# Hybrid diffusion backbone on one core: how the mixers are entered, how the third one turns its heads, and what its drain holds

### Which function is being tuned?

```python
def rms_norm(x, g):
    y = xf * lax.rsqrt(jnp.mean(xf * xf, axis=-1, keepdims=True) + RMS_EPS)
    return (y * g.astype(jnp.float32)).astype(x.dtype)

def modulate(x, g, shift, scale):
    return rms_norm(x, g) * (1 + scale) + shift
...
    for i in range(DEPTH):
        kind, j = i % N_MIXERS, i // N_MIXERS
        ...
        xp = half_ffn(xp, mp[0], mp[1], mp[2], norm_ff1[i], ff1_w_gu[i], ff1_w_down[i])
        xs = half_ffn(xs, ms[0], ms[1], ms[2], norm_ff1[i], ff1_w_gu[i], ff1_w_down[i])
        hp = modulate(xp, norm_mix[i], mp[3], mp[4])
        hs = modulate(xs, norm_mix[i], ms[3], ms[4])
        ...
        elif kind == 2:
            cq, ckv, kr = mla_compress(hs, c_w_down[j], c_q_lnorm[j], c_kv_lnorm[j])
            q = mla_queries(cq, c_w_uq[j], c_q_norm[j], ang_c)
            k_l, v_l = mla_keys_values(ckv, kr, c_w_ukv[j], c_k_norm[j], ang_c)
            k_c, v_c = mla_keys_values(cache_c_kv[:, j], cache_c_krope[:, j], c_w_ukv[j], c_k_norm[j], None)
            o = block_attention(q, jnp.concatenate([k_l, k_c], axis=1), jnp.concatenate([v_l, v_c], axis=1))
            os_ = merge_heads(o, c_w_o[j])
        ...
        xp = xp + mp[5] * op
        xs = xs + ms[5] * os_
        xp = half_ffn(xp, mp[6], mp[7], mp[8], norm_ff2[i], ff2_w_gu[i], ff2_w_down[i])
        xs = half_ffn(xs, ms[6], ms[7], ms[8], norm_ff2[i], ff2_w_gu[i], ff2_w_down[i])
```

### What does the change do?

The diff has four parts. The turns of the third mixer are made in one piece, and its values step is no longer taken ahead. At a mixer's entry the squares of the last slice are not added into ssq; TensorE sums ssq and these squares into the same banks, and one filler product in place of two stands before that. The mixer's input is signalled separately for the context columns and the latent columns of each slice, on VectorE, ScalarE and TensorE. And the first three products of the third output block, of pair 0, run in the last iteration of the drain.

```diff
-    drain = {..., 18: ([(0, 6)], [(1, 6)])}
+    drain = {..., 18: ([(0, 6)], [(1, 6), (2, 0)])}
...
-            for c in (x_updated, sq_ready, ssq_ready):
+            for c in (x_updated, sq_ready):
                 c.mark(s, KD)
+            ssq_ready.mark(s, KD if stage_kind(s + 1) == "F" else KD - 1)
...
             for c in (xr_ready, h_hi_ready, h_ready):
-                if c is not xr_ready or kind != "F":
+                if kind != "F":
+                    c.mark(s, 2 * KD)
+                elif c is not xr_ready:
                     c.mark(s, KD)
...
+            def mixer_stats(s):
+                pe.wait_ge(ssq_ready.sem, ssq_ready.after(s - 1, KD - 2))
+                for t in range(TT):
+                    pe.matmul(ps[:, t, 0:1], ssq[:, t * P:(t + 1) * P], ones[:, 0:1], start=True, stop=False)
+                pe.wait_ge(sq_ready.sem, sq_ready.after(s - 1, KD - 1))
+                for t in range(TT):
+                    mm = pe.matmul(ps[:, t, 0:1], sq[1][:, t * P:(t + 1) * P], ones[:, 0:1], start=False, stop=True)
+                mm.then_inc(stats_made.sem, 1)
...
                 for k in range(KD):
-                    pe.wait_ge(h_ready.sem, h_ready.after(s, k))
                     for t in range(proj_tiles(kind)):
+                        if t < 2:
+                            pe.wait_ge(h_ready.sem, h_ready.after(s, 2 * k + t))
                         project(s, 0, t, (k,))
...
-            def turn_qk(s, p, half=None):
+            def turn_qk(s, p):
...
-                if half != 1:
-                    pe.wait_ge(qn_ready.sem, qn_ready.after((s, g)))
+                pe.wait_ge(qn_ready.sem, qn_ready.after((s, g)))
...
                 for i, (what, n, w) in enumerate(qkt_types(kind, p)):
-                    if half is not None and i // 2 != half:
-                        continue
...
+                if p == 0 and m == 2:
+                    pe.wait_ge(w_split_hi.sem, w_split_hi.after(s, n))
+                    pe.wait_ge(w_split_lo.sem, w_split_lo.after(s, n))
...
                 if kind != "F":
-                    stay_busy(2, B_WARM)
-                    stats(s)
+                    stay_busy(1, B_WARM)
+                    mixer_stats(s)
                     stay_busy(1, B_WARM)
                     broadcast(s)
...
-                    if b >= 3 and b - 3 not in values_ahead:
+                    if b >= 3:
                         values(s, b - 3)
                     if b % 2 == 1 and b + 1 < BATCHES:
-                        if kind == "C":
-                            turn_qk(s, (b + 1) // 2, 0)
-                            if b >= 3:
-                                values(s, b - 2)
-                                values_ahead.append(b - 2)
-                            turn_qk(s, (b + 1) // 2, 1)
-                        else:
-                            turn_qk(s, (b + 1) // 2)
+                        turn_qk(s, (b + 1) // 2)
...
             def modulated_hi(s, k):
...
-                act.wait_ge(xr_ready.sem, xr_ready.after(s, k))
-                act.activation(h_hi[:, k, 0:P], tmp[k % 2][:, 0:P], ACT.Identity, bias=shift[:, 0:1])
-                act.activation(h_hi[:, k, P:N_TOK], tmp[k % 2][:, P:N_TOK], ACT.Identity,
-                               bias=shift[:, 1:2]).then_inc(h_hi_ready.sem, 1)
+                for c, (i, j) in enumerate(((0, P), (P, N_TOK))):
+                    act.wait_ge(xr_ready.sem, xr_ready.after(s, 2 * k + c))
+                    act.activation(h_hi[:, k, i:j], tmp[k % 2][:, i:j], ACT.Identity,
+                                   bias=shift[:, c:c + 1]).then_inc(h_hi_ready.sem, 1)
...
-                dve.tensor_scalar(msq[:, 0:TT], ps[:, B_NORM, 0:TT], 1.0 / D, RMS_EPS, ALU.mult,
+                sums = ps[:, B_NORM, 0:TT] if stage_kind(s) == "F" else ps[:, 0:TT, 0]
+                dve.tensor_scalar(msq[:, 0:TT], sums, 1.0 / D, RMS_EPS, ALU.mult,
                                   ALU.add).then_inc(ms_ready.sem, 1)
...
+                def by_norm(k):
+                    for c, (i, j) in enumerate(parts):
+                        dve.scalar_tensor_tensor(out=tmp[k % 2][:, i:j], in0=x[:, k, i:j], scalar=m[:, KD + k, c:c + 1],
+                                                 in1=ps[:, B_NORM, i:j], op0=ALU.mult,
+                                                 op1=ALU.mult).then_inc(xr_ready.sem, 1)
+
                 def low(k):
...
+                    for c, (i, j) in enumerate(parts):
+                        dve.wait_ge(h_hi_ready.sem, h_hi_ready.after(s, 2 * k + c))
+                        dve.scalar_tensor_tensor(out=h_lo[:, k, i:j], in0=tmp[k % 2][:, i:j], scalar=m[:, k, c:c + 1],
+                                                 in1=h_hi[:, k, i:j], op0=ALU.add,
+                                                 op1=ALU.subtract).then_inc(h_ready.sem, 1)
...
+                by_norm(0)
+                by_norm(1)
+                for k in range(2, KD):
+                    low(k - 2)
+                    dve.wait_ge(h_ready.sem, h_ready.after(s, 2 * k - 3))
+                    by_norm(k)
...
-                add_squares(s, m, par)
+                if m < DN_STEPS - 1 or stage_kind(s + 1) == "F":
+                    add_squares(s, m, par)
```

More of the change, by code:

```diff
@@ L181, in ahead @@
         table = {12: [(0, 0)], 13: [(0, 1), (0, 2)], 14: [(0, 3)], 15: [(0, 4), (0, 5)]}
-    drain = {16: ([(1, 0), (1, 1)], [(1, 2)]), 17: ([(1, 3), (1, 4)], [(1, 5)]), 18: ([(0, 6)], [(1, 6)])}
+    drain = {16: ([(1, 0), (1, 1)], [(1, 2)]), 17: ([(1, 3), (1, 4)], [(1, 5)]), 18: ([(0, 6)], [(1, 6), (2, 0)])}
     if b in drain:
@@ L1095, in _ @@
                 pe.wait_ge(mixer_in, n_loads[kind])
-                values_ahead = []
                 for b in range(BATCHES + 3):
@@ L1556, in norm @@
                 m = mod[:, 3 * KD * (s % 3):3 * KD * (s % 3 + 1), :]
-                def low(k):
[L1559 to L1574, removed]
+                parts = ((0, P), (P, N_TOK))
+                def by_norm(k):
[3 more added lines that the diff above has]
+                                                 op1=ALU.mult).then_inc(xr_ready.sem, 1)
+                def low(k):
+                    for c, (i, j) in enumerate(parts):
[9 more added lines that the diff above has]
+                    by_norm(k)
                 low(KD - 2)
```

### What does the profiler show before the change?

The page is one execution under the profiler, slowest core; times in us unless marked ns, Lnnn a source line. Parts: engine busy times, 40 slices in busy tenths (PEclk is TensorE's granted clock), DMA queues, the critical chain, the costliest instruction groups (busy, mean ns, idle before and its releaser), DMA issues.

```text
span 2966.1 us, 44341 instructions
## 1 busy us (share of the span) xinstructions
PE 2905.4 (98%) x17575; PEld 2810.4 (95%) x17575; DVE 2287.9 (77%) x3506; ACT 1247.2 (42%) x2001; POOL 127.7 (4%) x135
## 2 busy tenths in 40 slices
PE   8999999999999999999999998899999999999999
PEld 6999879999999988999999987799999999889999
DVE  6899887888788877888788767678888887677653
ACT  3332464433333366443333247644333333554432
POOL 0000110000000010000000011000000001320000
PEclk9999999999999999999999999999999999999999
DMA  7556314555455512555555521155545555324332
GB/s 287 205 216 223 127 40 168 191 193 211 172 190 209 190 67 94 191 186 203 187 189 209 195 93 52 58 190 187 209 186 191 191 210 187 107 61 183 127 138 96
DMA packets 87721, 490.21 MB, mean 165 GB/s; under 512 B 11824, under 2 KB 13168, under 8 KB 51376
## 3 DMA queue, kind: packets, MB, share of 16 engines
q1 hardware_dynamic: 83696, 480.42, 43.9%
q0 software_dynamic: 3904, 8.24, 1.1%
HBM read 485.33 MB, written 3.29 MB: 165 GB/s over the span
## 4 chain that ended last, share of the span: by engine, by line
PE 54%; issue 38%; DVE 5%; ACT 2%; DMA 1%; POOL 0%; SPq 0%; DVEq 0%; POOLq 0%; ACTq 0%
PE ps L752 16%; PE ps L771 8%; PE ps L757 8%; PE ps L792 6%; PE ps L952 4%; PE ps L775 4%; PE ps L736 1%; PE ps L896 1%; PE ps L931 1%; DMA boot<-in_mod_w 1%; DVE w_lo L1471 1%; PE ps L881 1%; PE ps L1025 1%; PE ps L874 1%; PE ps L842 0%
## 5 line engine op out<-in xcount | busy, mean ns | idle before, releaser
L752 PE MATMUL ps<-h_hi,w_hi 128*128 128x386 f32 x2688 | 908.2, 338 | 0.2 <-ACT w_hi L1147 0.2
L752 PE MATMUL ps<-h_lo,w_hi 128*128 128x386 f32 x2688 | 893.3, 332 | 0.0
L1471 DVE TENSOR_TENSOR w_lo<-w_raw,w_hi 128x2048 fp32r<-128x2048 f32 (+3 forms) x282 | 706.3, 2505 | 34.9 <-ACT w_hi L1147 34.4
L1491 DVE CUSTOM_DVE_ANT_0 F_junk<-F_slab,cond,mod_b 128x1024 f32<-128x1024 f32 x544 | 707.0, 1300 | 12.7
L1147 ACT ACTIVATE w_hi<-w_raw 128x2048 fp32r<-128x2048 f32 (+4 forms) x278 | 578.7, 2082 | 16.4 <-DMA w_raw<-in_ffn_dn 11.2
L752 PEld LDWEIGHTS ps<-h_lo,w_hi 128*128 128x128 f32 x2688 | 512.5, 191 | 0.0
L752 PEld LDWEIGHTS ps<-h_hi,w_hi 128*128 128x128 f32 x2688 | 503.0, 187 | 0.5 <-ACT w_hi L1147 0.5
L757 PE MATMUL ps<-h_hi,w_lo 128*128 128x386 f32 x2688 | 494.3, 335 | 0.0
L771 PE MATMUL ps<-F_act_hi,w_hi 128*128 128x384 f32 x1408 | 473.6, 336 | 0.0
L771 PE MATMUL ps<-F_act_lo,w_hi 128*128 128x384 f32 x1408 | 473.3, 336 | 0.0
L757 PEld LDWEIGHTS ps<-h_hi,w_lo 128*128 128x128 f32 x2688 | 468.9, 187 | 0.0
(11 more groups left out here) (358 smaller groups left out, 3323.8 us busy)
## 6 DMA issues: line engine op xcount, KB each, us to landing
w_raw<-in_ffn_gu SPq DMA_DIRECT2D x176, 1024.0 KB, 4.8
F_slab<-in_mod_w SPq DMA_DIRECT2D x272, 512.0 KB, 5.6
w_raw<-in_ffn_dn SPq DMA_DIRECT2D x64, 1408.0 KB, 6.4
w_raw<-in_d_w SPq DMA_DIRECT2D x8, 1536.0 KB, 7.0
boot<-in_mod_w SPq DMA_DIRECT2D x8, 1024.0 KB, 10.2
w_raw<-in_a_w SPq DMA_DIRECT2D x4, 1536.0 KB, 6.5
w_raw<-in_b_w SPq DMA_DIRECT2D x4, 1536.0 KB, 6.6
w_raw<-in_c_w SPq DMA_DIRECT2D x8, 544.0 KB, 3.7
```

The lines of the kernel that those rows point to most:

```text
L752: pe.matmul(ps[:, 2 * par + u, 0:N_MOVE], w[0][:, k, u, :], h[:, k, :], start=(k == 0 and h is h_hi), stop=False)
L1471: dve.tensor_tensor(w_lo[par][:, 0:w], w_raw[par][:, 0:w], w_hi[par][:, 0:w], ALU.subtract).then_inc(w_split_lo.sem, 1)
L1491: dve.tensor_tensor_reduce(out=junk[:], in0=w, in1=cond[:, c, :], scale=scale, scalar=mod_b[:, n:n + 1], op0=ALU.mult, op1=ALU.add, accum_ ...
```

### How fast was the old version?

| what | value |
|---|---|
| median of 3 runs | 2965.1 us (2964.03 to 2967.75) |
| profiled execution, own time | 2967.97 us |
| profiled execution, span | 2966.1 us |
| TensorE busy | 2905.4 us (98%) |
| VectorE busy | 2287.9 us (77%) |
| ScalarE busy | 1247.2 us (42%) |
| mean granted TensorE clock | 0.997 of full speed |
| share of the chain that ended last: TensorE / "issue" / VectorE / ScalarE | 54% / 38% / 5% / 2% |

### What did the forecast say?

The prediction took TensorE, busy for 98% of the span, to bound the kernel; entries 4.0, drain 2.1 and turns 2.7 us summed to 8.8 us less, so 2956.3 us, with a range of 2950.5 to 2961.5 us.

### Did it help?

Run time stayed within half a per cent, down by 0.23%.

The changed kernel took 2959.56 us (median of 20 runs, 2956.03 to 2961.61), the kernel before 2965.25 us (20 runs, 2963.91 to 2968.24). The ratio is 0.9977, 95% interval 0.9970 to 0.9984: 6.8 us less by the ratio (4.7 to 8.9 us), 5.7 us by the medians. The profiled execution of the changed kernel took 2960.13 us, its span is 2958.3 us, 7.8 us less than that of the kernel before. TensorE is busy for 2905.9 us, against 2905.4 us: taken together only idle time went.

What follows compares the result with a forecast made beforehand.

Steps and rivals of the forecast that it cites:

- the 0.2% that the forecast named: Whole kernel: chances of 0.78 for faster by over 0.2%, 0.19 for within 0.2%, 0.03 for slower.
- Entries: Mixer entry, four times: last addition into ssq and two VectorE waits leave the chain; 1.0 us each, 4.0 us in all.
- VectorE reaches that split only 0.6 + 0.4 = 1.0 us earlier: Mixer entry, second weight chunk's split: 0.6 us from the addition and handoff; limits TensorE's 1.2 us to 1.0 us.
- Turns: Third mixer, six of seven turns: without the values step between query and key turns, scores come 0.45 us earlier; 2.7 us.
- a reserve of the forecast: Third mixer: VectorE paces it, so the turns could give less than 2.7 us.
- the moved values step costs nothing where it goes: Third mixer, next batch: the values step fits where TensorE waited 4.8 us in six waits for raw keys.
- Drain: Drain, four times: three third-block products, about 0.5 us, fill TensorE's 0.6 us wait for the last low part; 2.1 us.
- The way to a slower kernel: Turns expose both copies, 1.0 us seven times, and the clock falls at an entry: 2972 us; chance of slower 0.03.

### Why was the prediction right, and which of its sizes were wrong?

The forecast was 2956.3 us, 8.8 us less, by TensorE idling less at three kinds of places; the changed kernel took 2959.6 us, 5.7 us less, inside the range of 2950.5 to 2961.5 us. The ratio of 0.9977 says 0.23% faster; its interval, 0.16 to 0.30%, leaves out zero, but not a gain below the 0.2% that the forecast named. The main cause of the gain is the shorter entry of the four mixers: with the entries alone the kernel took 2960.99 us against 2966.66 us, 5.7 us less, while the turns alone and the drain alone gave 1.3 us each, within intervals that hold zero.

- **Entries: forecast 1.0 us each, 4.0 us in all; measured 1.3 us each, 5.2 us in all.** The mechanism held: the addition into the sum of squares left the chain, and both waits of VectorE, 0.22 and 0.21 us, went. The size failed at the step "VectorE reaches that split only 0.6 + 0.4 = 1.0 us earlier". Between the first filler and the split of the second chunk of weights 16.68 us passed before (1023.40 to 1040.08 us) and 15.47 us after (1020.98 to 1036.45 us), 1.21 us less. The sums came 0.59 us earlier, as forecast (the broadcast began 4.16 us after the first filler before, 3.57 us after). The rest, 0.6 instead of 0.4 us, is what the two waits were worth: with nothing to wait for, the low parts start 0.09 us before the operations ahead of them have ended (1026.53 us, against 1025.23 + 1.39 = 1026.62 us), so each wait of 0.2 us cost 0.3 us. The forecast was right that this split would hold TensorE. Its first products came 1.29 us earlier, as they now start 0.50 us behind the start of the first low part (1026.53 to 1027.03 us) where it was 0.89 us (1029.85 to 1030.74 us); those with the second chunk came 1.20 us earlier. But at the mixer's first turn it had the 1.3 us again, as its wait there of 0.21 us for the normed heads had gone.
- **Turns: forecast 2.7 us for six turns; measured about 1.7 us.** That VectorE paces this mixer was a reserve of the forecast and is what the traces show: TensorE waits 9.0 us for the normed heads before and after. Only the way from the turn to the next scores counts, and it became 0.40 us shorter (3.59 to 3.19 us) where 0.45 us was taken. From the scores of one pair of heads to those of the next it took 16.34 us (1805.71 to 1822.05 us) and takes 15.94 us (1797.73 to 1813.67 us). With filler in both kernels five turns give 0.40 us each: the last turn begins 149.71 us after the mixer's first product before and 147.72 us after, 1.99 us less. The whole mixer fell from 196.64 to 194.64 us, and 0.3 us of that is the drain's, so 1.7 us is the turns'. Of the six waits for raw keys, four vanished, but that was not worth 2.6 us: the waits for the query copy grew by 1.7 us, and the rest is time that VectorE's chain decides. The step that failed is that the moved values step costs nothing where it goes. While TensorE still waits before the next turn, that holds. Behind the last turn it has no such wait, and the step of 0.8 us stands in its way: from the last pair's first scores to the second run of turned probabilities behind them 5.52 us pass in the changed kernel with filler (1877.15 to 1882.67 us), and 4.78 us (1880.01 to 1884.79 us) in the kernel with filler and only the entries changed. That takes back the 0.4 us of the sixth turn and 0.3 us more. The step at its new place, in the changed kernel with filler:

```profile
1880.47 0.88 PE L952 MATMUL ps<-C_pt,w_raw 128*64 128x128 f32 x12
```

- **Drain: forecast 0.5 us a mixer, 2.1 us in all; measured 0.3 us a mixer, 1.3 us in all.** Three products do stand in the wait for the last low part, and there they won all of their time: starts that were 0.89 us apart are 0.38 us apart. The step that failed is that this would be kept: TensorE now comes to the fifth output block before the third block's residual, which frees its bank, has ended on VectorE (1151.26 us; the product starts at 1151.40 us), and gives 0.19 us back. The same gap stood in the kernel with the drain changed alone.
- **The sum.** 5.2 + 1.7 + 1.3 = 8.2 us against 8.8 us forecast: the entries gave more than forecast, the turns and the drain less, and that the misses nearly cancelled is luck. With most falls of the clock removed by filler in both kernels the change measured 8.6 us (2963.98 and 2955.36 us, on two chips), and 6.8 to 7.8 us between runs of the same mean clock.
- **The granted clock was not in the sum.** The medians differ by 5.7 us, and runs of either kernel spread over 4 to 6 us: those with the higher mean clock are the faster ones (2956.6 us at 0.999 and 2961.3 us at 0.996 in the changed kernel). In the first series the kernel before had a median of 2965.25 us; in two later ones, of the same kernel, 2966.66 and 2966.41 us. The interval of the ratio, 4.7 to 8.9 us, holds both the 5.7 us and the 8.2 us. Why one series held more executions with few falls than another is open.
- **The way to a slower kernel** was that each turn exposes both copies, 1.0 us, seven times, and the clock falls at an entry. Each turn exposes 0.34 us of one copy, and inside a chain that is shorter all the same. In the changed kernel's profile the clock stayed at 1.00 at all four entries. It did fall at the first one in two profiles of kernels with the new entry and filler (0.69 and 0.77 in the 4 us from 320 us on), but with the old entry too, in the profiles of the turns alone and the drain alone (0.57 and 0.60). So no run shows that the new entry causes it.

By the Trainium skill, "TensorE: Matmul & The Clock Gate", Part 1, a monitor sets the array's clock to 1.2 or 2.4 GHz by how busy TensorE has recently been, and its watching isn't tied to the kernel's start. The traces agree with both. In the kernel before the granted clock was 0.64 and then 0.50 in the 8 us around and behind a wait of 3.5 us (412 to 420 us), and with filler in that wait it was 1.00. And on the same instructions, from the start to the first mixer's entry, it was 1.00 there in one execution of the kernel before and 0.57 and 0.60 in executions of the two kernels that differ from it only further on.

### What carries over to other kernels?

Price an operation taken out of a chain that holds every engine in full, but price work moved into a wait by what it will meet next: here 0.52 us of moved products won 0.3 us, because the next bank wasn't free any earlier, and a values step moved into later waits cost nothing but for the last one, which met no wait and cost 0.7 us. In a loop paced by one engine, count only the stretch from that engine's result to its next input (0.40 us here), not the other engine's waits (4.8 us). And where the effect is under 0.3%, compare runs at the same mean granted clock, or hold the clock with filler in both kernels: that narrowed the spread from 4 to 6 us down to 1.3, 1.6 and 2.9 us in the three kernels that had it.

### What did the runs show of the hardware?

- A kernel whose TensorE is busy for 98% of its span still loses time to the granted clock. In the profiled execution of the kernel before it fell at or behind waits of 3.5 us in the first mixer and of 1.4 and 2.7 us in the third. Summed over slices of 4 us, the part of the clock that wasn't granted (one minus the granted share, times 4 us) makes 8.6 us, and the same 8.6 us in the changed kernel at partly other places. Twelve filler products of 0.94 us, placed in the waits, made the changed kernel 4.2 us faster than in the first series (2959.56 to 2955.36 us) and the kernel before 2.4 us (2966.41 to 2963.98 us, interval 0 to 5.3 us).
- Twice as many signals on VectorE cost nothing that can be seen: a slice of the mixer's input took 1.44 us of VectorE before (its low parts began at 1029.85 and 1031.29 us) and 1.43 us after (1026.53 and 1027.96 us). The Trainium skill, "VectorE: DVE Perf Modes", under "The DRAIN you can't avoid", says of a chain of copies that a signal behind each one costs nothing extra; this trace agrees.
